# Layer 0's q and k products taken by quarters of the contraction rows, with the modulation's chunks between them

### What does this kernel compute?

```python
def ada_mod(cond, w, b):                       # w: mod_w[i], 2048 x 12288
    m = silu(cond) @ w + b
    return split(m, 6)                         # shift, scale, gate (mixer), shift, scale, gate (MLP)

for i in range(2):
    hp = rms_norm(xp, norm_mix[i]) * (1 + mp[1]) + mp[0]      # context; hs for the latent tokens alike
    q, k, v = split(hp @ na_wqkv)              # i == 0: attention, then @ na_wo
    ...                                        # i == 1: bidirectional SSD scan, then @ ssm_w_out
    xp = xp + mp[2] * mixer
    hp = rms_norm(xp, norm_mlp[i]) * (1 + mp[4]) + mp[3]
    xp = xp + mp[5] * (relu(hp @ mlp_w1[i]) ** 2 @ mlp_w2[i])
```

### What does the change do?

The 32 M chunks ahead of q are cut to 8: the shift and the scale of the first 512 features. q and k are one phase of 32 groups, each with **one** product chunk: for each quarter of the contraction rows, four groups of q's columns and four of k's. A quarter's partial sums are added in `qT` and `kT` by `finish`. Between a quarter's eight product chunks stand twelve M chunks (two ahead of each of the first four product chunks on PE, one ahead of each of the last four): the shift and scale of the next quarter and one further set. The last quarter has four M chunks. v, wo and the up phases stay mixed; down phase 2 of layer 0 becomes mixed as well, so that the counts come out: 436 L and 192 M as before.

The strips are combined by four transposes of `m_rows` against the identity, and DVE sums four columns each (`reduce_sum`) before it adds the bias. PE issues them in the product chunk after the M chunks, behind that chunk's second block, or in the second M chunk of the next set, no longer at the end of a group. `MROW` alternates between banks 7 and 4. ACT copies the rows before it splits the next group's first chunk, not after.

At the start ACT issues the conditioning vectors, mod_b[0], the identity and x; POOL only the other rows. PE takes four M chunks as soon as the conditioning rows are in, then the other rows and x, then the other four. `biasm` and other tables are loaded after the 16th q/k product chunk, and DVE masks `biasm` in the v phase. The first operand is made from X times the reciprocal root (DVE), then scaled and shifted by ACT (eight 128x128 instructions a quarter).

```diff
-    ph = [Phase("mod", "mod", "M", 8, mod=(0, 0))]
-    for j, kind in enumerate("qkv"):
-        ph.append(Phase(kind, kind, "LM", 4, w=wqkv[0], c0=j * D, mod=(0, 8 + 4 * j), operand="HL"))
+    ph = [Phase("mod", "mod", [pat("MMMM")] * 2)]
+    quarters = [pat("L" + m, k) for k in range(4) for m in (("MM",) * 4 + ("M",) * 4 if k < 3 else ("M",) * 4 + ("",) * 4)]
+    ph.append(Phase("q", "q", quarters, w=wqkv[0], c0=0, operand="HL"))
...
+            q_phase = ph[1]
+            for rep in range(32):
+                k, g = rep // 8, rep % 8
+                for mg in rows_done(q_phase, rep):
+                    copy_rows(mg)
+                split(split_ahead(1, rep))
+                if g == 5 and k < 3:
+                    first_operand(k + 1)
+                gi = q_phase.G0 + rep
+                for b in range(4):
+                    act.wait_ge(w_read, 4 * nth[l_T(q_phase, rep, 0)] + b + 1)
+                    if gi:
+                        act.wait_ge(group_out, gi)
+                    nc.scalar.activation(U[:, b, :], bank[b][:, TOK:2 * TOK], ACT.Copy).then_inc(evac, 1)
...
+                        if rep < 8:
+                            i = nc.vector.tensor_scalar(to, Uall, scale, None, ALU.mult)
+                        else:
+                            i = nc.vector.scalar_tensor_tensor(to, Uall, scale, to, ALU.mult, ALU.add)
...
+                    if nxt is not None:
+                        split(nxt)
+                    if p.kind == "q":
+                        if rep:
+                            finish(rep - 1)
+                        beside(rep, 0)
...
+            def beside_q(rep, c):
+                k, g = rep // 8, rep % 8
+                for mg in rows_done(ph[1], rep):
+                    mod_bias(mg)
+                    if MODS[mg][1] == 5 + k:
+                        scale_ready(k + 1)
+                if k < 3 and g == 1:
+                    times_root(k + 1)
+                if k < 3 and g == 6:
+                    first_low(k + 1)
...
-                        for b in range(4):
-                            i = nc.tensor.matmul(MCOL[:, 2 * b:2 * b + 2], m_rows[:, b * P:(b + 1) * P], comb[:, :],
-                                                 start=True, stop=True)
+                for b in range(4):
+                    i = nc.tensor.transpose(MCOL[:, b * P:(b + 1) * P], m_rows[:, b * P:(b + 1) * P], ident[:, :])
+                i.then_inc(m_cols, 1)
...
+            pe.wait_ge(cond_rows, 64)
+            nc.tensor.transpose(bank[0][:, 0:P], rows[:, 0, :], ident[:, :]).then_inc(par_t, 1)
+            pe.wait_ge(init, 1)
+            pe.wait_ge(cond_in, 1)
+            for T in range(4):
+                strips(T)
```

More of the change, by code:

```diff
@@ L112, in layout @@
[L112 to L115, removed]
-    for p in ph:
[L117 to L120, removed]
+            ph.append(Phase(f"up{layer}_{quarter}", "w1", [plain if layer else mixed] * 4, w=w1[layer], c0=quarter * D,
+                            operand="HL"))
@@ L121, in layout, with chunk_source @@
+            ph.append(Phase(f"down{layer}_{quarter}", "res", [mixed if layer == 0 and quarter < 3 else plain] * 4,
+                            w=w2[layer], k0=quarter * KT, operand="HID", layer=layer, gate=5 * KT))
+    t = g = 0
+    for p in ph:
+        p.T0, p.G0, p.t0 = t, g, []
+        for chunks in p.groups:
+            p.t0.append(t)
+            t += len(chunks)
+        g += p.n if p.has_l else 0
     return ph
-def chunk_source(ins, p, col0, typ, q):
+def chunk_source(ins, p, rep, typ, q, m):
@@ L763, in beside_wout @@
                                          bias=col[:, 3:4]).then_inc(y_root, 1)
[L765 to L769 removed]
+            phase(13, beside=beside)
+            phase(14, norm_next=True, beside=beside_wout)
+            norm(G_END["wout"], ph[15])
+            for k in range(15, 23):
+                phase(k, norm_next=k == 22)
             act.wait_ge(group_out, G_END["down1_3"])
@@ L876, in body @@
-                    if rep == p.n - 1:
-                        if "L" in p.pat and p.kind != "mix":
-                            finish(rep, 0)
-                        if "M" in p.pat:
-                            mod_bias(rep, 0)
-                runs(dve, p, body)
+                        split(nxt)
+                    if p.kind == "q":
+                        if rep:
+                            finish(rep - 1)
+                        beside(rep, 0)
+                    elif beside:
+                        beside(rep, len(ls) - 1)
@@ new lines, in mod_bias @@
+            def mod_bias(mg):
+                dve.wait_ge(m_cols, mg + 1)
+                layer, g = MODS[mg]
+                bias = PAR[:, layer, 4 * g:4 * g + 4].unsqueeze(2).to_broadcast([P, 4, 2])
+                out = modv[:, layer, 4 * g:4 * g + 4, :]
+                strips = MCOL[:, :].rearrange("p (b s c) -> p b c s", b=4, s=4)[:, :, 0:2, :]
+                link(nc.vector.reduce_sum(out, strips, AX.X))
+                nc.vector.tensor_tensor(out, out, bias, ALU.add).then_inc(mod_out, 1)
@@ L1157, in beside_wout @@
                     link(nc.vector.reciprocal(rbc[:, :], rbc[:, :]))
-            phase(14, beside)
-            phase(15, beside_wout)
-            cur[0] = ph[16].T0
-            norm(1, 4 * KT, 3 * KT, PAR[:, 2, 112:128], ph[16])
-            for k in range(16, 24):
+            phase(13, beside)
+            phase(14, beside_wout)
+            norm(1, 4 * KT, 3 * KT, PAR[:, 2, 112:128], ph[15])
+            for k in range(15, 23):
                 phase(k)
```

516 lines of the change are left out of this document (265 added, 251 removed).

### What does the profiler show before the change?

The page is one execution under the profiler, slowest core; times in us unless marked ns, Lnnn a source line. Parts: engine busy times, 40 slices in busy tenths (PEclk is TensorE's granted clock), DMA queues, the critical chain, the costliest instruction groups (busy, mean ns, idle before and its releaser), DMA issues. The chain is left out here.

```text
span 3002.8 us, 41472 instructions
## 1 busy us (share of the span) xinstructions
PE 2891.5 (96%) x17295; PEld 2357.6 (79%) x17295; DVE 1721.7 (57%) x2471; ACT 1333.8 (44%) x1929; POOL 77.1 (3%) x94
## 2 busy tenths in 40 slices
PE   5799999989999999999889999999989999999997
PEld 2477778767777777878778888888878888888886
DVE  1444346465455445545567877777556656666665
ACT  0233335333333333434346777777334444444443
POOL 2000000000000000000000001121000000000000
PEclk7799999999999999999989999999999999999998
DMA  9888884868888888587357677675554565565652
GB/s 342 303 298 299 303 300 182 299 236 298 303 306 299 303 299 296 197 281 260 127 167 235 210 228 228 204 227 172 189 162 154 183 192 187 185 194 184 193 188 80
DMA packets 378570, 697.71 MB, mean 232 GB/s; under 512 B 12192, under 2 KB 55392, under 8 KB 377360
## 3 DMA queue, kind: packets, MB, share of 16 engines
q1 hardware_dynamic: 373568, 676.38, 66.1%
q0 software_dynamic: 4816, 18.69, 1.9%
HBM read 686.50 MB, written 8.52 MB: 231 GB/s over the span
## 5 line engine op out<-in xcount | busy, mean ns | idle before, releaser
L798 DVE TENSOR_TENSOR w_lo<-raw,w_hi 128x1024 fp32r<-128x1024 f32 x872 | 1036.5, 1220 | 960.3 <-ACT w_hi L505 960.1
L1206 PE MATMUL bank<-HL,w_hi 128*128 128x512 f32 x4368 | 1427.0, 402 | 48.9 <-DVE HL L902 44.9
L505 ACT ACTIVATE w_hi<-raw 128x1024 fp32r<-128x1024 f32 x872 | 884.0, 1048 | 1193.5 <-PE bank L1206 549.4
L1206 PE MATMUL bank<-HID,w_hi 128*128 128x512 f32 x2560 | 819.0, 397 | 0.0
L1206 PEld LDWEIGHTS bank<-HL,w_hi 128*128 128x128 f32 x4368 | 683.9, 190 | 150.1 <-issue 98.5
L1205 PE MATMUL bank<-HL,w_lo 128*128 128x256 f32 x2184 | 611.5, 280 | 0.0
L1208 PE MATMUL bank<-HL,w_lo 128*128 128x256 f32 x2184 | 609.9, 279 | 0.0
L1205 PEld LDWEIGHTS bank<-HL,w_lo 128*128 128x128 f32 x2184 | 413.5, 189 | 100.7
L1208 PEld LDWEIGHTS bank<-HL,w_lo 128*128 128x128 f32 x2184 | 414.6, 190 | 87.9
L1206 PEld LDWEIGHTS bank<-HID,w_hi 128*128 128x128 f32 x2560 | 394.4, 189 | 40.8 <-issue 39.4
L1205 PE MATMUL bank<-HID,w_lo 128*128 128x256 f32 x1280 | 356.5, 278 | 0.0
(11 more groups left out here) (201 smaller groups left out, 1238.4 us busy)
## 6 DMA issues: line engine op xcount, KB each, us to landing
raw<-in_mlp_w SPq DMA_DIRECT2D x256, 1024.0 KB, 5.5
raw<-in_mod_w SPq DMA_DIRECT2D x192, 1024.0 KB, 5.1
raw<-in_ssm_w_in SPq DMA_DIRECT2D x80, 1024.0 KB, 5.2
raw<-in_na_wqkv SPq DMA_DIRECT2D x48, 1024.0 KB, 7.3
raw<-in_ssm_w_out SPq DMA_DIRECT2D x32, 1024.0 KB, 5.0
raw<-in_na_wo SPq DMA_DIRECT2D x16, 1024.0 KB, 7.3
bc_prompt<-ac_scratch SPq DMA_DIRECT2D x16, 512.0 KB, 8.2
bc_sample<-ac_scratch SPq DMA_DIRECT2D x16, 512.0 KB, 8.4
```

The source lines that it names most:

```text
L505: nc.scalar.activation(w_hi[:, k % 2, u * n:(u + 1) * n], raw[:, T % RAW_SLOTS, u * n:(u + 1) * n], ACT.Copy).then_inc(hi_ready, 1)
L798: nc.vector.tensor_tensor(w_lo[:, k % 2, s], raw[:, T % RAW_SLOTS, s], w_hi[:, k % 2, s], ALU.subtract).then_inc(lo_ready, 1)
L1206: i = nc.tensor.matmul(bank[b][:, :], hi, a, start=first, stop=last)
```

### How fast was the old version?

| | |
|---|---|
| runs | 3008.78, 3010.16, 3010.29 us (median 3010.16) |
| profiled execution | 3004.6 us, of it the span 3002.8 us |
| PE, DVE, ACT, POOL busy in the span | 96%, 57%, 44%, 3% |
| TensorE clock granted, mean | 0.977 of full |
| HBM read | 686.5 MB |

### Did it help?

Faster: a run takes 1.8% less time than it did.

The changed kernel took a median of 2954.55 us (2953.85 to 2957.7, four runs) against 3009.47 (3006.81 to 3010.29, four runs) for the kernel before: a ratio of 0.9821, with a 95% interval of 0.9804 to 0.9838, or 55 us less. The forecast was 2952. The profiled execution took 2953.85 us with a span of 2951.9, against 3004.6 and 3002.8; the sum of the prediction gave 2946.7 for it, so by the profiled executions 58 us were forecast and 51 came.

A forecast was written before the change was run, and what follows sets the result against it. DMA was taken to bound the head up to the first product, PE the rest; -77.1 + 27.1 - 13.9 + 2 + 1 + 2 + 1 = -57.9 us from 3010.2 gave 2952, 8-in-10 range 2938 to 2982.

The forecast's parts named there:

- The bound and the two prices: Head against products: an M chunk costs 2.71 us of DMA in the head, 1.18 of PE between products; 23 moved cost 27.1.
- Start and first product: Head: conditioning in at 9 to 10 us, first product at 48.5 instead of 125.60, a gain of 77.1 us.
- One DMA for all issuing engines: Head: DMAs from several engines share the same 16 DMA engines, so x moved ahead is not free; otherwise 5 us shorter.
- Tables: Third q/k quarter: loading biasm and tables takes up to 6 us of DMA, mostly in spare time; price 2 (0 to 5).
- DMA in the q/k phase: A quarter's 20 chunks need 54.2 us of DMA against 60.1 of PE; first half even, price 1 us for the tie.
- Small groups: q and k: the 6.2 us DVE and ACT loop per chunk is hidden in 28 of 32 groups; cost 2 us.
- Combination: Strips behind the first product: 40 at 0.88 us become 46 by transposes at 0.46 each, a gain of 13.9 us.
- Behind k: After k's end: 9 us come back, from down phase 2's 16 M chunks (18.9) less the cheaper combinations.
- A: q/k phase: every product chunk waits about 1 us more, for a bank or a chunk, giving 2984; chance 0.22.
- B: q/k phase: PE waits for each chunk's whole evacuation and split, 9.4 us against 7.2, giving 3022; chance 0.04.
- C: Head: x, the rows and PE's order keep the first product until 60 rather than 48.5, giving 2963; chance 0.08.
- D: Between products: transposes do not pipeline, a combination costs 1.10 us instead of 0.46, giving 2981; chance 0.04.

The follow-up runs named there:

- e3: Changed kernel with all 32 M chunks of shift and scale ahead of the norm again: 2998.4 us, ratio 0.9969 to the kernel before.
- e11: Kernel before with only its strip combination changed to four transposes and DVE's sum of four columns, at the old place: 2992.16 us, ratio 0.9955 to the kernel before.
- e2: Changed kernel with the old combination by four small f32 products in place of the transposes, still mid-chunk: 2976.45 us, ratio 0.9898 to the kernel before.
- e7: Changed kernel with another head order, PE taking rows and x after two M chunks: 2948.72 us, ratio 0.9805 to the kernel before.
- e9: Changed kernel with the tables started after the 28th q/k product chunk instead of the 16th: 2945.83 us, ratio 0.9800 to the kernel before.
- e1: Changed kernel with the tables started after the 24th q/k product chunk instead of the 16th: 2949.04 us, ratio 0.9805 to the kernel before.
- e4: Changed kernel with 36 mixed groups ordered M M L L M M L L instead of M L M L M L M L: 2960.12 us, ratio 0.9846.
- e12: Changed kernel with mixed groups in order M M L L on PE but loaded by SP as L M M L: 2931.17 us, ratio 0.9752 to the kernel before.
- e5: Changed kernel with one idle 1.22 us DVE instruction more in each q/k group: 2963.87 us, ratio 0.9855 to the kernel before.
- e6: Changed kernel with two idle 1.22 us DVE instructions more in each q/k group: 2991.63 us, ratio 0.9950 to the kernel before.

### Why was the prediction right, point by point?

The mechanism was as forecast: e3 shows that the moved M chunks bring most of the gain, and e11 and e2 what the transposes add. That the median came within 3 us of 2952 is partly luck. By the profiled executions the sum is 7 us off, and its terms are off both ways: the start, the combinations and the tables by 3, 3 and 6.5 us too good, the M chunks, the last groups and the tie of DMA by 3, 1 and 1 too dear.

- **The bound and the two prices.** Right. M chunks in the head cost 2.71 us of DMA; e3 has the first product 116.86 - 51.45 = 65.4 us later for 24 of them, 2.73 each. Between products the prediction had 1.18 for one; it is 1.20 alone and 1.04 in a pair. It was worked out from groups in which M chunks never stood side by side, and so could not show the switch; the eleven pairs behind the first product gave back 3.6 us. So the term of 27.1 is 23 x 1.20 - 3.6 = 24.0.
- **Start and first product.** 48.5 forecast, 51.45 measured. The conditioning (first M chunk at 10.69) was right. The fourth M chunk started at 20.72 and ended a good 2 us after the forecast, and the transposes of x ended 3 us after it. From the norm's sum to the first product 16.9 us were forecast and 16.9 measured. The gain was 74.2 instead of 77.1: mis-sized by 3. That x, issued early, slows the chunks was in the sum. What was not seen is that this order on PE also wasted time: x had landed at about 16 us, and e7 got 6 us from taking it then.
- **One DMA for all issuing engines.** The Trainium skill says (DMA: Bandwidth & Descriptors, "Issuing engines are not separate DMA queues") that DMAs started by several engines run on the same 16 DMA engines and interleave. The trace agrees once more, in a place where the prediction did not apply it: while POOL's tables load beside SP's chunks, PE waits 4.95 us for a chunk, and with the tables elsewhere (e9) it does not. The 11.3 us of the earlier trace rows are the time from issue to landing of one piece of the bias table; that the tables take some 6 us of DMA was well estimated (6.8 measured), and the change moved them into the stretch that it fills itself.
- **Tables.** The step that was mis-sized most: 2 us, with 0 to 5 as its ends, against 8.5 measured (e1, e9, and the 58.97 against 67.51 of the two quarters). The 6 us of spare DMA lie in the second half of a quarter, the tables came in its first, where 12 chunks need 32.5 of 33 us; and the clock fell behind PE's wait. The sum had "even" for that half and should have booked all of the tables' time.
- **DMA in the q/k phase.** Otherwise right: the second quarter took 58.97 us and PE was busy throughout, with 60.1 forecast; the 1 us for the tie did not show.
- **Small groups.** Right: hidden in 28 of 32. The loop is 5.7 and not 6.2 us; the last four groups cost 1 us in place of 2.
- **Combination.** The prediction read 0.88 as the price of one before, from its start to the next M chunk. It costs the group 0.78 (see the run with the transposes alone). With 0.44 for the new one the gain is 40 x 0.78 - 46 x 0.44 = 11.0 and not 13.9, 0.34 less for each in place of 0.42, and a mixed group took 27.53 (27.4 forecast). The same reading made the M chunk 0.02 too cheap.
- **Behind k.** The prediction had 9, of which 1 in v; 11.3 came. By the groups: 32 mixed ones at 27.53 - 27.87 are -10.9, the four of down phase 2 at 27.53 - 22.29 are +21.0, together +10.1. Of the other 1.2 us most stands at the norm ahead of the up phases, where PE waits 8.31 us for its operand (7.18 before) and ACT splits the next chunk before it empties the banks of wo's last group, all four in one go at 553.06. That this order is the cause is likely from e4 and e12 (above), but not tested for this place.
- **Rivals.** A (each small group leaks 1 us) does not hold in the changed kernel, but e5 and e6 show how near it is: 1.22 us more on DVE cost 10 us, 2.44 cost 39. B did not occur. C did to the 3 us above. D is out: transposes between products are spaced at 0.11 us.

With what was measured in place of the forecast terms the sum reads -74.2 + 24.0 - 11.0 + 1 + 0 + 8.5 + 1.2 = -50.5, against the -50.9 of the spans.

### What carries over to other kernels?

If the start of a kernel is bound by DMA for small results and its middle by TensorE, cut the first operand along the contraction, so that the first products need only a part of those results, and put the rest of the loads between products; the partial sums then cost evacuations that the inserted work itself can hide. Book every transfer that is moved (tables, too) against the half quarter into which it falls, not against the average. Where an in-order engine splits the next chunk before it empties the banks, the load order decides: issue first what that engine waits for, even if TensorE uses it later.

### What was not expected of the hardware?

- Two M chunks side by side cost 2.07 us of PE, two apart 2.40: a switch between 128x128 products and the 128x32 strips and back costs about 0.33 us. 72 of these less (two in each of 36 groups) would be 24 us by that; e12 measured 0.0069 of the time, 21.
- A wait of 4.95 us of PE cost its group 8.0: behind it PE was busy again, but at a granted 0.50 (1.2 GHz) from 184 to 188 us, and the M chunk at 183.47 took 1.94 us instead of 1.06. The clock was back at 1.00 by 190.
- A transpose of 128x128 f32 lasts 0.27 us and adds 0.11 between products (four in 0.44); four small products of the same input took 0.91 there, and 0.78 at the end of a group.
- The tables' 1.38 MB, of which 1 MB is read in 256-byte pieces, took 6.8 us of all DMA engines; weight chunks of that size take 3.6 us at 387 GB/s.
